# Twenty-four merge gates computed earlier and kept in SBUF, with a weight ring of three slots

## The edit

- All 24 gates of a layer are computed ahead of the merge: in layer 0 one each while the GLA recurrence ends (`last`), after it (`kv`) and after the first scores (`scores`), two beside the attention's preparation (`prep`), 18 spread in halves over the attention loop, one after it; in layer 1 one, two, two, two, then three in `prep`, 13 in the loop, one after. They are kept in SBUF (`gate_home`); the arena grows by 4096 floats a partition, and the ring goes from four slots to three.
- The sigmoid becomes (1 + tanh(x/2))/2: ScalarE does the Tanh, VectorE computes (e + 1) * product in one instruction, and the factor 0.5 goes into the output's gate. The bias is halved once.
- The rotation and duplication of q and k (`att_prep`) moves from after GLA into GLA's output loop; its transposes use two pairs of PSUM banks in turn.
- The squares for the SSD and GLA norms move from before the attention to ScalarE's part of the attention loop.
- The `r` projections stand each after its tile's GLA output. `pe_turn_y` takes the three SSD/GLA parts of every tile first and the attention's part last, and only that part waits for the attention's outputs.

```diff
-RING = 4
+RING = 3
...
+def gla_gates(l):
+    return ({"ready": 0, "last": 1, "kv": 1, "scores": 1, "prep": (1, 1)} if l < NL - 1 else
+            {"ready": 1, "last": 2, "kv": 2, "scores": 2, "prep": (2, 1)})
...
-        arena = sb("arena", [P, 22528])
+        arena = sb("arena", [P, 26624])
...
+        def halves(l, step):
+            parts = [(index, part) for index in gates_at(l, "loop") for part in range(2)]
+            n = 8 * len(tiles_of(l)) + 2
+            return parts[step * len(parts) // n:(step + 1) * len(parts) // n]
...
         def pe_gla(pe, l):
...
                     for _, index in z_groups(l, t + 1):
                         pe_group(pe, l, "z", index)
                 else:
-                    pe_group(pe, l, "r", tiles[0])
+                    fill("last")
...
+            fill("kv")
             pe.wait_ge(s("kv_done", l), count("kv_done", l, TT))
-            pe_group(pe, l, "r", tiles[1])
...
             scores(1, tiles[1])
+            fill("scores")
...
                 ins.then_inc(s("gy_full", l), 1)
+                pe_group(pe, l, "r", t)
                 if q + 2 < len(tiles):
-                    pe_group(pe, l, "r", tiles[q + 2])
                     scores(q + 2, tiles[q + 2])
...
         def pe_att(pe, l):
             for t in range(TT):
+                if t % 2 == 0:
+                    for index in gates_at(l, ("prep", t // 2)):
+                        pe_group(pe, l, "gate", index)
                 pe.wait_ge(s("att_prep", l), count("att_prep", l, t + 1))
-                if t:
-                    pe.wait_ge(s("qk_turned", l), count("qk_turned", l, t))
+                if t >= 2:
+                    pe.wait_ge(s("qk_turned", l), count("qk_turned", l, t - 1))
...
                     scores(*seq[i])
+                for index, part in halves(l, i):
+                    pe_group(pe, l, "gate", index, part)
                 if 1 <= i <= len(seq):
                     turn(*seq[i - 1])
...
         pe_layer, merge:
             for j in range(3):
                 for i in range(KO):
-                    pe_group(pe, l, "gate", (j, i))
                     pe_group(pe, l, "prod", (j, i))
                     if l < NL - 1 and i % 4 == 3:
                         for c in early_mods(2 * j + i // 4):
...
         act_gate (replaces the sigmoids of the merge):
+            act.activation(dst, ps[...], ACT.Tanh, scale=0.5,
+                           bias=Cl("gate_b")[:, n:n + 1]).then_inc(free["act"], 1)
...
         dve_merge:
-                    dve.tensor_tensor(dst if j == 0 else e, ps[:, bank, 0:w], e, ALU.mult)
+                    dve.scalar_tensor_tensor(out=e, in0=e, scalar=1.0, in1=shaped(ps[:, bank, 0:w], e),
+                                             op0=ALU.add, op1=ALU.mult)
```

More of the change, by code:

```diff
@@ L104, in early_mods, with gates_at @@
     return range(2 * n, 2 * n + 2) if n < EARLY // 2 else range(0)
+def gla_gates(l):
+    return ({"ready": 0, "last": 1, "kv": 1, "scores": 1, "prep": (1, 1)} if l < NL - 1 else
+            {"ready": 1, "last": 2, "kv": 2, "scores": 2, "prep": (2, 1)})
+def gates_at(l, place):
+    at = 0
+    for name, n in gla_gates(l).items():
+        for part, m in enumerate(n if isinstance(n, tuple) else (n,)):
+            if place == ((name, part) if isinstance(n, tuple) else name):
+                return [divmod(g, KO) for g in range(at, at + m)]
+            at += m
+    if place == "loop":
+        return [divmod(g, KO) for g in range(at, 3 * KO - 1)]
+    return [divmod(3 * KO - 1, KO)]
@@ L107, in plan_layer, with z_order, add @@
+def z_order(l, tiles, step):
+    every = [(b, t) for b in range(2) for t in tiles]
+    return every[step * len(every) // TT:(step + 1) * len(every) // TT]
 def plan_layer(l):
-    act, dve = "act", "dve"
     tiles = list(range(TT)) if l < NL - 1 else [2, 3]
+    out = []
+    def add(kind, indices, owner=l):
+        out.extend((kind, index, owner) for index in indices)
     def mods(numbers):
-        return [(("mod", c, 0), [("mod", c, dve)]) for c in numbers] if l == 0 else []
-    out = mods(range(FIRST_MODS))
+        if l == 0:
+            add("mod", numbers)
+    mods(range(FIRST_MODS))
@@ L115, in plan_layer @@
     for b in range(3):
[L116 to L128, removed]
+        add("xbc", range(b * 4, b * 4 + 4))
+        mods(late_mods(b))
+    add("dt", range(TT))
+    mods(late_mods(3))
+    add("qk", range(4))
+    add("gates", [0])
+    add("v", range(TT))
+    add("attq", tiles)
+    add("attkv", range(TT))
+    add("z", z_order(l, tiles, 0))
@@ L129, in plan_layer @@
+    add("gate", gates_at(l, "ready"))
+    for step in range(1, TT):
+        add("z", z_order(l, tiles, step))
+    for place in ("last", "kv", "scores"):
+        add("gate", gates_at(l, place))
+    add("r", tiles)
+    for place in (("prep", 0), ("prep", 1), "loop", "end"):
+        add("gate", gates_at(l, place))
     for j in range(3):
         for half in range(2):
-            pairs = []
-            for i in range(4):
-                pairs += [("gate", (j, half * 4 + i), act), ("prod", (j, half * 4 + i), dve)]
@@ L134, in plan_layer @@
-            out.append((("pair", j, half), pairs))
+            add("prod", [(j, half * 4 + i) for i in range(4)])
             if l < NL - 1:
-                out += [(("mod", c, l + 1), [("mod", c, dve)]) for c in early_mods(2 * j + half)]
-    out.append((("outs", 0), [("out", (half, t), dve) for t in tiles for half in range(2)]))
+                add("mod", early_mods(2 * j + half), l + 1)
+    add("out", [(half, t) for t in tiles for half in range(2)])
     if l < NL - 1:
-        out += [(("mod", c, l + 1), [("mod", c, dve)]) for c in range(EARLY, 12)]
+        add("mod", range(EARLY, 12), l + 1)
@@ L141, in plan_layer @@
     return tiles, out
+BLOCK = {"mod": lambda i: ("mod", i), "xbc": lambda i: ("xbc", i // 4), "z": lambda i: ("z", i[0]),
+         "gate": lambda i: ("mg", i[0], i[1] // 4), "prod": lambda i: ("wbr", i[0], i[1] // 4), "out": lambda i: ("out", i[0])}
+BY_DVE = ("mod", "dt", "prod", "out")
 def plan():
-    loads, groups, find = [], [], {}
+    loads, groups, find, load_of = [], [], {}, {}
     ordinal = {"act": 0, "dve": 0}
     for l in range(NL):
[L149 to L168, removed]
@@ new lines, in plan @@
+        for kind, index, owner in plan_layer(l)[1]:
+            block = BLOCK[kind](index) if kind in BLOCK else (kind, 0)
+            if (owner, block) not in load_of:
+                load_of[owner, block] = len(loads)
+                loads.append({"layer": l, "owner": owner, "block": block, "slot": len(loads) % RING})
+            need = load_of[owner, block]
+            engine = "dve" if kind in BY_DVE else "act"
+            n = len(groups)
+            ordinal[engine] += 1
+            groups.append({"layer": owner, "kind": kind, "index": index, "engine": engine,
+                           "ordinal": ordinal[engine], "bank": n % NSTREAM, "load": need, "number": n})
+            find[owner, kind, index] = n
+            loads[need]["last"] = n
@@ L284, in build @@
         TMP = 17408
+        MERGED = 22528
         xn = region(TMP, TT, D)
@@ L330, in build @@
         pT = [region(18432 + i * 512, 4, P) for i in range(2)]
-        rt, ru = region(19456, 640), region(20096, 640)
-        kdup = region(20736, TT, 2, 2, 64)
+        rope = [[region(at, 640), region(at + 640, 640)] for at in (MERGED + 5 * TOK, 8192)]
+        kdup = region(4096, TT, 2, 2, 64)
+        squares = region(19456, 512)
         ass = sm(TT, 10)
@@ L337, in build, with gate_home, shaped @@
         yT = region(14336, 16, TOK)
-        merged = region(0, KO, TOK)
+        merged = region(MERGED, KO, TOK)
         gate_e = [region(4096 + i * 512, 512) for i in range(2)]
         gate_bc = region(8192, 2, D)
+        def gate_home(l, j, i):
+            if j == 0:
+                a, b = span_of(l)
+                return merged[:, i, a:b]
+            if l == NL - 1:
+                return merged[:, i, 0:256] if j == 1 else region(i * 256, 256)
+            if j == 1:
+                return gg[:, i, :] if i < 4 else region((i - 4) * TOK, TOK)
+            return region(2048 + i * TOK, TOK) if i < 6 else att[:, :, 512 + (i - 6) * P:512 + (i - 5) * P]
+        def shaped(ap, like):
+            return ap if len(like.shape) == 2 else view(ap, TT, P)
         o[0] = 0
@@ L441, in z_groups @@
             tiles = tiles_of(l)
-            every = [(b * len(tiles) + i, (b, t)) for b in range(2) for i, t in enumerate(tiles)]
-            return every[step * len(every) // TT:(step + 1) * len(every) // TT]
+            return [(b * len(tiles) + tiles.index(t), (b, t)) for b, t in z_order(l, tiles, step)]
         def n_inters(l):
@@ L454, in fills, with norm_sums @@
             return groups_[step * len(groups_) // n:(step + 1) * len(groups_) // n]
+        def halves(l, step):
+            parts = [(index, part) for index in gates_at(l, "loop") for part in range(2)]
```

(114 more changed lines are left out.)

69 lines of the change are left out of this document (25 added, 44 removed).

## What the kernel has to compute

```python
gates = sigmoid(p['merge'] + gate_b).reshape(bsz, n, 3, D)        # p = h @ w_in; 3 x 1024 = 24 blocks of 128
merged = (gates[:, :, 0] * (y_gla @ w_br_a)                       # K = 512
          + gates[:, :, 1] * (y_att @ w_br_b)                     # K = 512
          + gates[:, :, 2] * (y_ssd @ w_br_c))                    # K = 1024
x = x + gate1 * (merged @ w_out)
x = x + gate2 * moe_ffn(modulate(x, ...), router_w, router_b, w1, w3, w2)
```

## Where the time went without the edit

| | before |
|---|---|
| median of 3 runs | 3035.35 us (3017.11 to 3071.99) |
| profiled execution, its own time | 3045.0 us |
| span in the profile | 3043.2 us |
| busy, PE / PEld / DVE / ACT / POOL | 2726.0 / 1665.0 / 695.4 / 449.0 / 199.5 us |
| HBM read, mean rate | 605.00 MB, 208 GB/s |
| mean granted TensorE clock | 0.908 |

### Its profile

The page is one execution under the profiler, slowest core; times in us unless marked ns, Lnnn a source line. Parts: engine busy times, 40 slices in busy tenths (PEclk is TensorE's granted clock), DMA queues, the critical chain, the costliest instruction groups (busy, mean ns, idle before and its releaser), DMA issues.

```text
span 3043.2 us, 59261 instructions
## 1 busy us (share of the span) xinstructions
PE 2726.0 (90%) x27098; PEld 1665.0 (55%) x27098; DVE 695.4 (23%) x1420; ACT 449.0 (15%) x736; POOL 199.5 (7%) x189
## 2 busy tenths in 40 slices
PE   5988998799999979999999759988899859999995
PEld 3456644565444455666666426645578636666663
DVE  3425464221110320000000053455211210000001
ACT  2111131331000200000000032222310100000000
POOL 1011100400000020000000000110200010000000
PEclk9988999679999979999999869988579979999997
DMA  8350010003341369999999722211014369999994
GB/s 326 140 183 28 28 42 28 28 1 139 137 168 62 128 245 406 410 406 395 401 404 399 275 97 76 70 55 56 0 70 154 123 248 415 405 403 408 399 395 174
DMA packets 143217, 633.54 MB, mean 208 GB/s; under 512 B 13696, under 2 KB 28832, under 8 KB 108288
## 3 DMA queue, kind: packets, MB, share of 16 engines
q1 hardware_dynamic: 114832, 575.17, 48.5%
q0 software_dynamic: 13040, 43.36, 4.0%
q10 hardware_dynamic: 15232, 13.38, 1.3%
HBM read 605.00 MB, written 26.86 MB: 208 GB/s over the span
## 4 chain that ended last, share of the span: by engine, by line
PE 79%; DVE 7%; DMA 5%; issue 5%; ACT 2%; POOL 1%; SPq 0%; ACTq 0%; POOLq 0%; DVEq 0%
PE ps L803 31%; PE ps L1128 21%; PE ps L1153 10%; PE ps L1018 2%; PE ps L1042 2%; DMA arena<-in_w 2%; PE ps L988 1%; PE ps L863 1%; PE ps L849 1%; PE ps L1112 1%; DMA ring<-in_w_in 1%; PE ps L1031 1%; PE ps L1021 1%; DMA ring<-in_w_mod 1%; PE ps L1141 1%
## 5 line engine op out<-in xcount | busy, mean ns | idle before, releaser
L1128 PE MATMUL ps<-arena,hT 128*32 128x256 f32 x13056 | 718.5, 382 | 7.4 <-DMA arena<-in_w 5.1
L1128 PEld LDWEIGHTS ps<-arena,hT 128*32 128x32 f32 x13056 | 420.1, 111 | 294.3 <-issue 7.8
L803 PE MATMUL ps<-hT,ring 128*128 128x512 f32 (+1 forms) x1280 | 472.9, 524 | 16.0 <-DVE hT L1544 6.1
L803 PEld LDWEIGHTS ps<-hT,ring 128*128 128x128 f32 x1280 | 244.1, 193 | 221.3 <-issue 194.5
L803 PE MATMUL ps<-ring,hT 128*128 128x512 f32 (+2 forms) x768 | 285.9, 531 | 5.4 <-DVE xb L1746 3.6
L2017 DVE TENSOR_TENSOR hT<-ps,arena 128x768 f32<-128x768 f32 x34 | 32.5, 956 | 1050.5 <-ACT arena L1494 1050.5
L803 PEld LDWEIGHTS ps<-ring,hT 128*128 128x128 f32 x768 | 146.2, 211 | 130.2 <-issue 122.6
L1153 PE MATMUL ps<-arena,hT 128*32 128x256 f32 x3264 | 188.2, 387 | 8.1 <-issue 4.2
L1153 PE MATMUL ps<-xb,hT 128*32 128x256 f32 x3264 | 182.3, 379 | 0.0
L803 PE MATMUL ps<-arena,ring 128*128 128x512 f32 (+1 forms) x512 | 172.9, 486 | 0.0
L1153 PEld LDWEIGHTS ps<-arena,hT 128*32 128x32 f32 x3264 | 104.2, 112 | 79.1 <-issue 13.6
(11 more groups left out here) (286 smaller groups left out, 2376.1 us busy)
## 6 DMA issues: line engine op xcount, KB each, us to landing
arena<-in_w SPq DMA_DIRECT2D x170, 2048.0 KB, 10.3
xb<-in_w SPq DMA_DIRECT2D x34, 2048.0 KB, 10.9
ring<-in_w_in SPq DMA_DIRECT2D x30, 2048.0 KB, 8.4
ring<-in_w_mod SPq DMA_DIRECT2D x24, 2048.0 KB, 12.0
y_scratch<-arena ACTq DMA_DIRECT2D x136, 96.0 KB, 7.8
ring<-in_w_br_c SPq DMA_DIRECT2D x4, 2048.0 KB, 12.7
ring<-in_w_out SPq DMA_DIRECT2D x4, 2048.0 KB, 8.0
ring<-in_w_br_a SPq DMA_DIRECT2D x4, 1024.0 KB, 5.1
```

The lines of the kernel that those rows point to most:

```text
L803: ins = pe.matmul(dst, left(k), right(k), start=(k == 0), stop=(k == ks - 1))
L1128: ins = pe.matmul(ps[32 * q:32 * q + 32, 2 + g, m * 256:(m + 1) * 256], xT[:, k, g * 32:(g + 1) * 32], ex_slot[slot][:, kk, q * 256:(q + 1 ...
```

## Expected

TensorE was taken to bound the kernel in both the merge and the attention loop. Idle time -45, clock -40 and starved merge +15 summed to -70 us, giving 2965 us, range 2890 to 3025.

## On the chip

Faster: a run takes 3.6% less time than it did.

| | before | after |
|---|---|---|
| median | 3026.23 us of 4 runs (3015.49 to 3071.99) | 2916.84 us of 4 runs (2914.29 to 2920.44) |
| ratio | | 0.9636, 95% interval 0.9587 to 0.9686 |
| profiled execution, its own time; span | 3045.0; 3043.2 us | 2917.48; 2915.7 us |
| mean granted TensorE clock | 0.908 | 0.942 |

The change makes the kernel 3.6% faster. First the page after: the time of each engine over the span. TensorE's matmul records are as many as before (27098), and yet they are busy for 2631.5 us instead of 2726.0: the same work ran at a higher clock.

A forecast was written before the change was run, and what follows sets the result against it.

The forecast's parts named there:

- TensorE bounds both the merge and the loop: Merge and attention loop: TensorE is the limit in both, so moving the gates changes where it works, not how much.
- The size of the gates: Gates moved out of the merges: 0.417 us a matmul, so 80 us in layer 0 and about 40 in layer 1.
- Idle, credit 45 us: Around GLA and before the loops: gates fill part of 68 us idle, and moved rotation and squares stop delaying TensorE; 45 us gained.
- Clock, credit 40 us: Half-clock stretches of 90 and 115 us: if the gap closes, the fall may come later, shorten or vanish; mean gain 40 us.
- Loss, debit 15 us: Layer 0's first four merge halves: 5 MB each takes 15 us against 9.6 us of matmuls, three slots hide less; 15 us lost.
- VectorE and ScalarE have room: Whole change: VectorE and ScalarE can take their altered work; no time was put on it.
- the scenario for the other side: Clock falls as before and again in the starved merge, three slots delay weights in other stages, idle gain is lost; 3045 us.

## Looking back

### Why the prediction had the direction and the range, but not the main reason

The main cause: the attention loops' small matmuls and transposes ran mostly at a granted clock of one half (1.2 GHz), and with the gates' large matmuls between them they run at full clock (2.4 GHz). In the profiled executions the loops' own work took 107.0 and 91.4 us before and 70.3 and 48.1 us after, 80 us less, though TensorE's waits in the loops before came to no more than 3 us in layer 0 and 1 us in layer 1. Taking the gates out of the loops alone and computing them right after brought the kernel from 2916.8 back to 3024.8 us. Second, the gates fill TensorE's waits in GLA: 69 us of gates fitted in while GLA itself, in both layers, got 3 us shorter, 72 us of gain. Of this 47 us are idle time that is gone (29.9 and 30.9 us before, 5.5 and 8.2 after), and the other 25 are clock, as the time at half in GLA fell from 50 to 3 us and from 50 to 7 us. Against that stand 31 us in three stages in which weights come later.

What the runs leave open is how the gates keep the clock up. They cover TensorE's waits for ScalarE at the loops' start, and they are large matmuls that bring the clock back soon after a fall. With only five gates in the loops the longer waits stayed, and the clock fell at them and came back while gate records ran; this speaks for both parts and does not weigh them. No run covered the waits with small matmuls.

- **TensorE bounds both the merge and the loop, so the gates' time is only moved.** Right. TensorE is busy for 130.00 of 130 us in layer 0's loop after and the merges got shorter by 153.5 and 83.4 us.
- **The size of the gates, 24 x 8 x 0.417 = 80 us and 40 us.** Wrong by a factor of two, and the first failing step. It took the 48 rows of a window for 48 matmuls of the program. In this trace one fp32 matmul of the program stands as two records, so a gate is 16 records and 6.87 us (3.45 in layer 1): 165 and 83 us. The sign was there to be read in the timeline of the merge before. That merge, which the text ahead of the change ends at about 860 us, ran from 696 to 995. The Trainium skill, "FP8 and Floating Point Precision", says that true fp32 takes four passes through the array; an estimate by that, 4 x 512 columns at 2.4 GHz, is 0.85 us a matmul, and the trace agrees (6.87 / 8 = 0.86).
- **Idle, credit 45 us.** Right in mechanism and size: 47 us of idle time went from the two GLA stages. Its parts were off, as five gates are 34 us and not 17, and ten are 34 and not 16. The moved rotation and squares are worth 14 us by themselves (2931.0 us with them put back).
- **Clock, credit 40 us, since a closed gap ahead of the loop might delay, shorten or prevent the fall.** Too small by 65 us, and the reason was wrong. The clock gave 80 us in the loops and 25 in GLA. With that gap closed and no gates in the loop, the clock still fell 3 us into layer 0's loop, in the second of two waits for ScalarE (1.1 and 2.7 us), and stayed at half for 140 us, 76 of which were seen busy without a gap. With gaps of 6 to 7 us opened again ahead of the loops and the gates in them, it was full all through the loops. So the gates in the loop decide, not the gap ahead of it. With 5 gates in each loop instead of 18 and 13, the loops had 24 and 7 us at half.
- **Loss, debit 15 us, in layer 0's merge starved of weights.** 11 us were measured there. TensorE's waits for weights rose by 7 us, and the clock was at half for 14 us. The sum behind the debit does not hold, though: it set 15 us of weights against 9.6 us of matmuls, and in the changed kernel the matmuls of the first half take 17.6 us, longer than the weights, so that the small debit came out near by luck. Another 20 us went where the sum had nothing: 11 ahead of layer 0's GLA and 9 after the output projection. The kernel before with three slots loses 9 and 8 us in the same places, which puts them down to the ring. The slots' effect on other stages stood only in the scenario for the other side.
- **VectorE and ScalarE have room.** Right for the changed kernel: in the merge of layer 0 TensorE waits for ScalarE once, for 0.8 us, and not for VectorE. With few or no gates in the loops, ScalarE did hold TensorE up there.

Against the profiled executions, which are 127.5 us apart, the idle credit was short by 2 us, the clock credit by 65 and the debit by 16, and 7 us gained in small amounts elsewhere were not in the sum of 70 us. The forecast of 2965 us started from 3035 us, 10 us below the profiled execution of the kernel before; that is how it stood where 2917 was measured.

The Trainium skill, "TensorE: Matmul & The Clock Gate", section "What's actually happening", says that the default is throttled and "activity releases the throttle". This case agrees only in part: large matmuls brought the clock back, but with the gates out of the loops it stayed at half over 76 us whose records were busy for 76.00 us. Its section "HAM oscillation" prices throttled time at half of its length. Here 140 us at half against 70.3 at full for the same loop agree.

### What to carry to other kernels

Read the granted clock stage by stage beside the busy time: a stage of small matmuls that is "100% busy" at half clock can be worth more than all of its visible waits. If there are large, independent matmuls elsewhere, put them between the small ones in many pieces, and over the loop's waits, not behind the loop in a block; here the same gates were worth 108 us more inside the loops than right after them. Before sizing a moved piece of work, take its duration from the timeline, from start to start, rather than a record's mean times the program's count; and if buffers are given up for it, count what each later stage of the kernel does with one load less in flight.

### What the runs showed of the hardware

- Short waits can be enough for a fall. In layer 0's loop without gates the clock fell in the second of two waits of 1.1 and 2.7 us, with TensorE busy for 20.00 of 20 us shortly before; with five gates in the loop it fell three more times, after waits of 0.7 us. In and around the loops, in all eight traces, no fall was seen without idle time of 0.7 us or more in the 4 us before it.
- Once at half, it can stay there over busy rows: for 76 us without a gap. It can also come back in the midst of small matmuls: in the kernel before, the same loop steps ran at half until 649.3 us and at full for 34 us from there.
- The time at half clock differs from run to run and makes most of the spread. For 12 runs of the kernel before, with half-clock time worked out as 2 x span x (1 - mean clock), 474 us of it went with a span of 3002 us and 572 us with 3044; a line through all twelve gives 0.39 us of time for each us at half. The kernels with many gates in their loops, whose loops never fall, spread over 3 to 6 us (2914.3 to 2920.4, 2975.2 to 2978.5, four runs each); those without spread over 42 to 44 us (2989.0 to 3033.0, 3052.1 to 3094.0).
- An idle stretch of 6 us ahead of the loop cost its own length and a dip of the clock of 7 us, no more; gates stood at the start of the loop behind it.
